# Adding expert rows to the residual in memory with an accumulating indirect DMA, in place of gathering and combining them at the end

**Profiler page.** How to read it: one execution, slowest core, us unless ns; L and a number is a source line. 1 busy time by engine, 2 the same in 40 slices (tenths; PEclk the granted TensorE clock), 3 DMA queues, 4 the chain that set the end, 5 groups by cost and what they waited for, 6 DMA issues and landing times.

```text
span 1467.5 us, 19395 instructions
## 1 busy us (share of the span) xinstructions
PE 1305.7 (89%) x6536; PEld 1037.9 (71%) x6536; DVE 919.1 (63%) x1389; ACT 688.6 (47%) x1084; POOL 109.0 (7%) x86
## 2 busy tenths in 40 slices
PE   1899999999996888999999963999999999999962
PEld 0679888888883555777878853777777777777730
DVE  3722111111016777666678877999999999999948
ACT  1611111221125766860021011888888888888722
POOL 0000000000000000000000000111111111111055
PEclk9999999999998999999999975999999999999986
DMA  9401122123229641003453276869951556196163
GB/s 355 160 29 58 37 50 58 57 101 108 90 97 331 221 180 59 1 30 101 129 196 117 110 281 233 334 245 398 393 222 66 220 223 235 57 376 228 54 226 132
DMA packets 115071, 241.98 MB, mean 165 GB/s; under 512 B 15893, under 2 KB 45333, under 8 KB 112969
## 3 DMA queue, kind: packets, MB, share of 16 engines
q1 hardware_dynamic: 98424, 195.99, 37.5%
q0 software_dynamic: 6192, 22.55, 4.5%
q10 hardware_dynamic: 10400, 22.71, 4.0%
HBM read 198.16 MB, written 43.06 MB: 164 GB/s over the span
## 4 chain that ended last, share of the span: by engine, by line
PE 81%; DVE 12%; DMA 2%; issue 2%; ACT 1%; ACTq 0%; DVEq 0%; SPq 0%; POOL 0%; POOLq 0%
PE ps L1410 19%; PE ps L1412 19%; PE ps L1411 19%; PE ps L1678 4%; PE ps L1679 3%; PE ps L1682 3%; PE ps L1491 2%; PE ps L1556 2%; DMA subc<-in_subln_w_dram 2%; PE ps L1516 1%; DVE hh L1320 1%; PE ps L1476 1%; PE ps L1542 1%; PE ps L1668 1%; PE ps L1377 1%
## 5 line engine op out<-in xcount | busy, mean ns | idle before, releaser
L1301 DVE TENSOR_TENSOR RL<-EXP,RH 128x1024 fp32r<-128x1024 f32 x312 | 367.6, 1220 | 9.9 <-ACT RH L837 7.7
L837 ACT CAST RH<-EXP 128x1024 fp32r x312 | 325.7, 1053 | 77.2 <-PE ps L1412 38.6
L969 DVE TENSOR_TENSOR WL<-WR,WH 128x2048 fp32r<-128x2048 f32 x20 | 45.8, 2291 | 234.3 <-ACT WH L707 234.3
L1410 PE MATMUL ps<-hTh,WH 128*128 128x512 f32 x480 | 187.9, 392 | 3.7 <-DVE hTl L984 3.7
L1411 PE MATMUL ps<-hTh,WL 128*128 128x512 f32 x480 | 187.7, 391 | 0.0
L1412 PE MATMUL ps<-hTl,WH 128*128 128x512 f32 x480 | 187.5, 391 | 0.0
L1410 PE MATMUL ps<-RH,xTh 128*128 128x512 f32 x416 | 162.9, 392 | 4.0 <-DVE RL L1301 4.0
L1412 PE MATMUL ps<-RL,xTh 128*128 128x512 f32 x416 | 162.7, 391 | 0.0
L1411 PE MATMUL ps<-RH,xTl 128*128 128x512 f32 x416 | 162.6, 391 | 0.0
L1410 PEld LDWEIGHTS ps<-hTh,WH 128*128 128x128 f32 x480 | 90.6, 189 | 23.0 <-issue 4.0
L1412 PEld LDWEIGHTS ps<-hTl,WH 128*128 128x128 f32 x480 | 90.7, 189 | 19.0
(11 more groups left out here) (292 smaller groups left out, 2229.7 us busy)
## 6 DMA issues: line engine op xcount, KB each, us to landing
EXP<-in_exp_w_dram SPq DMA_DIRECT2D x45, 2048.0 KB, 11.7
A<-in_ada_w_dram SPq DMA_DIRECT2D x8, 2048.0 KB, 13.2
WR<-in_w_in_dram SPq DMA_DIRECT2D x14, 1024.0 KB, 5.4
expert_rows<-ysb ACTq DMA_DIRECT2D x26, 512.0 KB, 4.5
gates<-gst ACTq DMA_DIRECT2D x32, 256.0 KB, 2.0
A<-in_ada_w_dram SPq DMA_DIRECT2D x8, 1024.0 KB, 10.7
expert_rows<-zero1k SPq DMA_DIRECT2D x4, 2048.0 KB, 17.8
gin<-gates SPq DMA_DIRECT2D x32, 256.0 KB, 2.8
```

The lines of the kernel that those rows point to most:

```text
L837: nc.scalar.copy(RH[ch % 4][:, :], EXP[:, bass.ds(off + ch * 1024, 1024)]).then_inc(chunk_hi, 1)
L969: v.tensor_tensor(WL[ci % 2][:, :], WR[ci % 2][:, :], WH[ci % 2][:, :].bitcast(F32), ALU.subtract).then_inc(w_lo, 1)
L1301: v.tensor_tensor(RL[ch % 4][:, :], EXP[:, bass.ds(off + ch * 1024, 1024)], RH[ch % 4][:, :].bitcast(F32), ALU.subtract).then_inc(chunk_lo, 1)
L1410: mm(out_, lh, rh, start=first, stop=False)
```

**Starting point.**

| what | value |
|---|---|
| median of three runs | 1473.06 us (1472.77 to 1478.87) |
| the profiled execution | 1469.62 us, span 1467.5 us |
| busy over the span: TensorE, VectorE, ScalarE, GpSimd | 89%, 63%, 47%, 7% |
| DMA, mean over the span | 165 GB/s |
| first product of the first expert block | 910.58 us |
| end of the last product of the last block | 1395.83 us |
| end of the last VectorE instruction | 1464.25 us |
| bytes set to zero in `expert_rows` by 4 DMAs | 8.4 MB |

**Reference program.**

```python
def moe(h, router_w, router_b, w1, w3, w2):
    e_idx, gate = route(ht, router_w, router_b)      # two experts and two weights per token
    ...
    def expert_block(args):
        xblk, e = args
        return (jax.nn.silu(xblk @ w1[e]) * (xblk @ w3[e])) @ w2[e]
    yb = lax.map(expert_block, (xb, blk_e)).reshape(P, D)
    y = jnp.zeros((T + 1, D), h.dtype).at[tok_buf].add(yb * w_buf[:, None].astype(h.dtype))
    return y[:T].reshape(B, S, D)

def reference(...):
    ...
        x = layer_norm(ALPHA * x + gate * y, ln_g[l, 0], ln_b[l, 0])
        shift, scale, gate = adaln(c, ada_w[l, 1], ada_b[l, 1])
        h = layer_norm(x) * (1.0 + scale) + shift
        y = moe(h, router_w, router_b, exp_w1[l], exp_w3[l], exp_w2[l])
        x = layer_norm(ALPHA * x + gate * y, ln_g[l, 1], ln_b[l, 1])
    return x
```

**Modification.** The residual tile is multiplied by ALPHA (on ScalarE) before it is stored to `moe_residual`, which gets 128 spare rows for the padding of blocks. A second small matmul at the start of the expert stage turns the routing weights into one value per row of each block. ScalarE applies it while it copies a block's rows from PSUM, GpSimd multiplies the rows by the column gate (VectorE for the last block), and GpSimd adds them to `moe_residual` by an indirect DMA with addition; the next one waits until it has landed. At the end SyncE loads the sums, one tile per DMA. The buffer `expert_rows`, the setting of it to zero, the final gathers, the diagonal matrices and their matmuls are gone, as are the two VectorE operations for gate and residual.

```diff
-        y_d = nc.dram_tensor("expert_rows", [MAXBLK * P, D], F32)
-        x2_d = nc.dram_tensor("moe_residual", [S, D], F32)
+        x2_d = nc.dram_tensor("moe_residual", [S + P, D], F32)
...
-                sp.dma_start(y_d[16 * P:MAXBLK * P, q * 256:(q + 1) * 256].rearrange("(a p) n -> p a n", p=P),
-                             zero1k[:, :].unsqueeze(1).to_broadcast([P, 16, 256])).then_inc(y_zero, 16)
+                sp.dma_start(x2_d[S:S + P, q * 256:(q + 1) * 256], zero1k[:, :]).then_inc(y_zero, 16)
...
+                    sp.wait_ge(x2_scaled, t)
                     sp.dma_start(x2_d[(t - 1) * P:t * P, :], X2[:, t - 1, :]).then_inc(x2_out, 16)
...
+            sp.wait_ge(idx_mm, 2)
+            sp.wait_ge(x2_out, 16 * NT)
+            for n_, dst in enumerate((gateA, gateB)):
+                sp.dma_start(dst[:, :], bass.AP(mod_d, (10 + n_) * BANK, [[0, P], [1, BANK]])).then_inc(gate_in, 16)
             nturn = sp.value_load(nturn_i[0:1, 0:1], min_val=NSLOT, max_val=NE)
...
-            sp.wait_ge(x2_out, 16 * NT)
-            for n_, src in enumerate((mod_d[10:12, :], ln_g[0, 1], ln_b[0, 1])):
-                row(comb_row(nturn, NT + n_), src, rowB_in)
-            x2r = EXP[:, bass.ds((nturn % NSLOT) * SLOT, NT * D)].rearrange("p (t d) -> p t d", t=NT)
-            sp.dma_start(x2r, x2_d.ap().rearrange("(t p) d -> p t d", p=P)).then_inc(x2_in, 16)
+            for n_, src in enumerate((ln_g[0, 1], ln_b[0, 1])):
+                row(comb_row(nturn, n_), src, rowB_in)
+            nblk = sp.value_load(nblk_i[0:1, 0:1], min_val=16, max_val=31)
+            wait_reg(y_out, nblk * 16)
+            for t in range(NT):
+                sp.dma_start(r2[:, t, :], x2_d[t * P:(t + 1) * P, :]).then_inc(r_in[t], 16)
             for t in range(NT):
                 sp.wait_ge(*((comb_out, t + 1) if t < NT - 1 else (comb_last, 1)))
-                sp.dma_start(out.rearrange("a (t p) d -> t p (a d)", p=P)[t], r2[:, t % 4, :]).then_inc(res_out[t % 4], 16)
+                sp.dma_start(out.rearrange("a (t p) d -> t p (a d)", p=P)[t], r2[:, t, :]).then_inc(res_out[t % 4], 16)
...
-            with pool.Fori(1, nblk + 1) as b:
-                pool.wait_ge(gathered, b * 16)
-                nc.gpsimd.tensor_copy(idx_c[:, 0:1], idx_u[:, bass.ds(b, 1)]).then_inc(idx_ok, 1)
-                pool.wait_ge(idx_ok, b + 1)
-                pool.wait_ge(xg_tr, b * 2)
-                pool.sem_inc(pool_go, 1)
-                gather(b)
-
-            pool.wait_ge(y_out, nblk * 16 + 16)
-            pool.wait_ge(gathered, nblk * 16 + 16)
-            pool.wait_ge(xg_tr, nblk * 2 + 2)
+            pool.wait_ge(wt_ok, 1)
+            nc.gpsimd.tensor_tensor(Bw[:, :, :, :], bsel[:, :, :].unsqueeze(2).to_broadcast([P, 16, 3, MAXBLK]),
+                                    wtri[:, :, :].bitcast(F32).unsqueeze(3).to_broadcast([P, 16, 3, MAXBLK]), ALU.mult).then_inc(bw_ok, 1)
+            pool.wait_ge(gathered, 16)
+            nc.gpsimd.tensor_copy(idx_c[:, 0:1], idx_u[:, 1:2]).then_inc(idx_ok, 1)
+            pool.wait_ge(idx_ok, 2)
+            pool.wait_ge(xg_tr, 2)
+            gather(1)
+
+            pool.wait_ge(y_a, 1)
+            nc.gpsimd.tensor_tensor(wcol[:, :], w96[:, 0, :], w96[:, 1, :], ALU.add).then_inc(wpool, 1)
+            nc.gpsimd.tensor_scalar(idx_f[:, :], w96[:, 2, :], padrow[:, 1:2], padrow[:, 0:1], ALU.mult, ALU.add).then_inc(wpool, 1)
+            pool.wait_ge(wpool, 2)
+            nc.gpsimd.tensor_copy(w96[:, 0, :], idx_u[:, :]).then_inc(wpool, 1)
+            pool.wait_ge(wpool, 3)
+            nc.gpsimd.tensor_tensor(idx_f[:, :], idx_f[:, :], w96[:, 0, :], ALU.add).then_inc(wpool, 1)
+            pool.wait_ge(wpool, 4)
+            nc.gpsimd.tensor_copy(idx_s[:, :], idx_f[:, :]).then_inc(wpool, 1)
+            pool.wait_ge(wpool, 5)
+            pool.wait_ge(x2_out, 16 * NT)
+            pool.wait_ge(y_zero, 64)
+            pool.wait_ge(gate_in, 32)
+
+            def scatter():
+                nc.gpsimd.indirect_dma_start(
+                    out=x2_d.ap(), out_offset=bass.IndirectOffsetOnAxis(ap=idx_sc[:, 0:1], axis=0), in_=ysb[:, :], in_offset=None,
+                    compute_op=ALU.add).then_inc(y_out, 16)
+
+            def add_rows(c, first=False):
+
+                pool.wait_ge(gathered, c * 16 + 32)
+                nc.gpsimd.tensor_copy(idx_c[:, 0:1], idx_u[:, c + 2:c + 3] if first else idx_u[:, bass.ds(c + 2, 1)]).then_inc(idx_ok, 1)
+                pool.wait_ge(idx_ok, c + 3)
+                pool.wait_ge(xg_tr, c * 2 + 4)
+                if not first:
+                    pool.sem_inc(pool_go, 1)
+                gather(c + 2)
+                if not first:
+                    pool.wait_ge(y_out, c * 16)
+                nc.gpsimd.tensor_copy(w_c[:, :], wcol[:, c:c + 1] if first else wcol[:, bass.ds(c, 1)]).then_inc(w_ok, 1)
+                pool.wait_ge(y_a, c + 2)
+                for n_, g_ in enumerate((gateA, gateB)):
+                    half = ysb[:, n_ * BANK:(n_ + 1) * BANK]
+                    nc.gpsimd.tensor_tensor(half, half, g_[:, :], ALU.mult).then_inc(wpool, 1)
+                nc.gpsimd.tensor_copy(idx_sc[:, :], idx_s[:, c:c + 1] if first else idx_s[:, bass.ds(c, 1)]).then_inc(wpool, 1)
+                pool.wait_ge(wpool, c * 3 + 8)
+                if not first:
+                    pool.sem_inc(pool_go, 1)
+                scatter()
+
+            add_rows(0, first=True)
+            last = pool.value_load(nblk_i[0:1, 1:2], min_val=15, max_val=30)
+            with pool.Fori(1, last) as c:
+                add_rows(c)
+
+            pool.wait_ge(y_out, last * 16)
+            nc.gpsimd.tensor_copy(w_c[:, :], wcol[:, bass.ds(last, 1)]).then_inc(w_ok, 1)
+            nc.gpsimd.tensor_copy(idx_sc[:, :], idx_s[:, bass.ds(last, 1)]).then_inc(wpool, 1)
+            pool.wait_ge(wpool, last * 3 + 6)
+            pool.wait_ge(y_gated, 2)
+            pool.wait_ge(gathered, last * 16 + 32)
             pool.sem_inc(pool_go, 1)
-
-            def rows_of(t):
-                for k in range(2):
-                    nc.gpsimd.indirect_dma_start(
-                        out=yg[:, t % 4, k, :], out_offset=None, in_=y_d.ap(),
-                        in_offset=bass.IndirectOffsetOnAxis(ap=slot_u[:, k, t:t + 1], axis=0)
-                    ).then_inc(comb_in[t % 4], 16)
+            scatter()
 
             nturn = pool.value_load(nturn_i[0:1, 0:1], min_val=NSLOT, max_val=NE)
-            for t in range(4):
-                rows_of(t)
-            for t in range(NT):
-                if t + 4 < NT:
-                    pool.wait_ge(comb_mm, t + 1)
-                    rows_of(t + 4)
-                if t >= 1:
-
-                    pool.wait_ge(comb_norm, t)
-                    R = r2[:, (t - 1) % 4, :]
-                    nc.gpsimd.tensor_tensor(R, R, comb_row(nturn, NT + 2), ALU.add).then_inc(comb_out, 1)
+            for t in range(NT - 1):
+                pool.wait_ge(comb_norm, t + 1)
+                nc.gpsimd.tensor_tensor(r2[:, t, :], r2[:, t, :], comb_row(nturn, 1), ALU.add).then_inc(comb_out, 1)
...
+                act.wait_ge(post_v, POST * t + 14)
+                nc.scalar.activation(X2[:, t, :], X2[:, t, :], ACT.Copy, scale=ALPHA).then_inc(x2_scaled, 1)
...
             def y_take(b):
 
                 act.wait_ge(chunk_used, b * NCH + NCH)
-                act.wait_ge(y_out, b * 16 + 16)
-                nc.scalar.copy(ysb[:, :], bank(5, BANK, 2)).then_inc(y_a, 1)
-
-            def y_send(b):
-
-                act.wait_ge(y_a, b + 2)
-                act.dma_start(y_d[b * P:(b + 1) * P, :] if isinstance(b, int) else y_d[bass.ds(b * P, P), :], ysb[:, :]
-                              ).then_inc(y_out, 16)
+                act.wait_ge(w_ok, b + 1)
+                nc.scalar.activation(ysb[:, :], bank(5, BANK, 2), ACT.Copy, scale=w_c[:, 0:1]).then_inc(y_a, 1)
...
                     if ch == 3 and not first:
                         y_take(b - 1)
-                    if ch == 5 and not first:
-                        y_send(b - 1)
+                    if ch == 1 and first:
+                        act.wait_ge(idx_mm, 2)
+                        nc.scalar.copy(w96[:, :, :].rearrange("p a b -> p (a b)"), bank(5, 3 * MAXBLK)).then_inc(y_a, 1)
...
-                nc.scalar.activation(wdiag[0][:, t, :], ident[:, :], ACT.Copy, scale=wk[:, 0, t:t + 1]).then_inc(comb_w, 1)
-            act.wait_ge(y_out, nblk * 16 + 16)
-            for t in range(NT):
-                nc.scalar.activation(wdiag[1][:, t, :], ident[:, :], ACT.Copy, scale=wk[:, 1, t:t + 1]).then_inc(comb_w, 1)
-
-            for t in range(NT):
+                act.wait_ge(comb, COMB * t + 4)
+                nc.scalar.activation(rstd[:, t:t + 1], rstd[:, t:t + 1], ACT.Sqrt).then_inc(comb_rs, 1)
                 act.wait_ge(comb, COMB * t + 6)
-                nc.scalar.activation(rstd[:, t:t + 1], rstd[:, t:t + 1], ACT.Sqrt).then_inc(comb_rs, 1)
-                act.wait_ge(comb, COMB * t + 8)
```

(116 more changed lines are left out.)

**Estimate beforehand.** TensorE was taken to bound the expert stage (busy 97.8 of 100 us), VectorE close behind at 91.8. From 1473 us, minus 25.5 at the tail, plus 5.5 before the experts, plus 2 in the blocks: 1455 us, range 1447 to 1470.

**After the run.** Change in run time: +0.77%.

The changed kernel takes 1484.4 us (median of 7, 1483.5 to 1487.6) against 1473.06 us before (median of 7 as well, 1470.0 to 1478.9); the ratio is 1.0077, with an interval of 1.006 to 1.0094. It is slower, by some 11 us.

The account below looks back on a forecast made before the run.

Parts of the forecast that it names:

- a gain of 25.5 us after the last expert block: After the last block: about 6 us from a shorter wait before the first tile, plus 19.6 us over eight tiles.
- a loss of 5.5 us before the first: Before the experts: SyncE waits for the new matmul and a long GpSimd product; first weight cast at 913.5, not 908.0.
- 2 us in the blocks: Expert blocks: GpSimd's multiplying (over 3 us a block) and second indirect DMA may slow VectorE; charged 2 us in all.
- 8% to spare: Expert stage: VectorE, busy 91.8 of 100 us, was said to have this slack, one reason to charge only 2 us.
- a ring of four chunks: Expert stage: VectorE's ring was named beside its spare time as a reason to charge only 2 us in all.
- The prediction's own rival: Blocks: GpSimd's gating and scatter slow VectorE's casts, TensorE waits 1.4 us in 25 blocks; 36 us, about 1489; slower 0.08.
- The pace at the end: Tiles after the last product: some 3.4 us each remains, just what GpSimd needs for the final addition (3.19 us).
- the two VectorE operations off the pace of each tile: Final tiles: two VectorE operations of 1.23 us leave each of eight tiles, a gain of 19.6 us.
- From the last product to the first tile: There 18.8 us of waiting gives way to 12.5: PSUM copy 1, last gating 1.4, scatter 7, first tile load 3.
- The store of the last tile: At the kernel's end: claimed to stay as it is.
- Setting 8.4 MB less to zero and scaling the residual: Scaling the residual and the zeroing of 8 MB were said to lie off the path.

**Why the prediction was wrong.**

The prediction was 1455 us, with a range up to 1470; measured were 1484.4 us. It had forecast a gain of 25.5 us after the last expert block, a loss of 5.5 us before the first and 2 us in the blocks. Measured were a gain of 16.1 us, a loss of 5.2 us and a loss of 24.7 us: the stretch from the first to the last product of the experts, called the expert stage below, grew from 485.3 to 510.0 us.

**The main cause** of the slower kernel is the pair of products by which GpSimd applies the column gate in every block. While a product runs, VectorE's subtraction that makes the low part of the expert weights (RL), which has two SBUF inputs, waits until the whole product is done, and the other way round; TensorE then waits for RL. With both products left out of the changed kernel, and everything else kept, the expert stage fell from 510.0 to 488.0 us and the kernel to 1462.7 us, which is 0.9933 of the time before. The Trainium skill says the same under "SBUF — State Buffer": by the section "Who interferes with whom", a VectorE instruction with two SBUF inputs contends with a GpSimd instruction that reads SBUF. By the section "SBUF: two separate sides", the one that starts first holds the shared port pair for its whole length and the other is fully blocked. This case's traces agree: the longest subtraction took 2320 ns, with a median of 1215 ns, and 1275 ns with the products gone; the products took 1.84 and 2.28 us (medians) where by itself one would take an estimated 1.2 us (half of an addition of twice the size, 2.34 us); TensorE's waits for RL inside the stage fell from 14.6 to 0.7 us.

**The step that failed: 2 us for the blocks.** The prediction said that GpSimd "may slow VectorE", but that VectorE has 8% to spare and a ring of four chunks, and charged 2 us. Measured were 24.7 us, 22.0 of them from the two products. Spare time was there, and it did absorb something, but the 2 us were not worked out from a load set against it. What counts is how long VectorE is held, that is, by how much its busy time in the stage exceeds the 440.4 us that it has without products, in the kernel before and in the changed one alike:

| kernel | VectorE held, us | stage longer by, us |
|---|---|---|
| changed, no product in the blocks | 0 | 0 (488.0) |
| changed, one product per block | 14.8 | 0.1 |
| before, two shorter products per block on a spare tile added, no scatter | 31.5 | 12.4 (over 485.3) |
| changed, two products per block | 42.6 | 22.0 |

Some 19 to 21 us of held time were absorbed (31.5 - 12.4 and 42.6 - 22.0), which is 0.8 us a block. Nearly all that came on top went into the stage: from the third row to the fourth 11.1 us more of hold went with 9.6 us more of loss, though these two rows stand on different kernels. The 8% would be 1.5 us of an 18.7 us block, but part of it is a wait that stays: before it multiplies by the second projection (`sig * bank(1)`) VectorE waits for TensorE's last product of the first eight chunks, 33.2 us in all before (1.28 us in each of 26 blocks) and still 15.0 us after (0.58 us). Two products hold it 1.7 us a block. That the ring of four chunks can shift such a hold but not make up for it when it comes in every block is argued; no run changed the ring. The prediction's own rival, in which GpSimd's gating and scatter slow VectorE's casts so that TensorE waits 1.4 us in each of 25 blocks, was the right mechanism, with the gating behind 22.0 of the 24.7 us. It had 36 us (1.4 x 25 is 35) where 22 to 25 came, and ending slower was given 8% as a chance. Its 1489 us lie near the measured 1484.4 us partly by luck, as it also took the gain elsewhere for 20 us where it was 10.9 (16.1 - 5.2).

The other 2.7 us of the stage (488.0 against 485.3 with no product at all) belong to what else was changed there, such as the scatter, the index copies and the scaling copy. The runs don't split them further. With a scatter without addition in place of the accumulating one the stage stayed at 510.2 us, so they are not the price of the addition.

**The pace at the end was mis-sized.** The prediction took the two VectorE operations off the pace of each tile, which left 3.4 us, and found that GpSimd's final addition, with 3.19 us, would still fit. Measured were 4.75 us a tile. The 3.19 us already held a wait: alone, the addition takes 2.34 us, and VectorE's centring (subtracting the mean and multiplying by the norm's weight), 1.28 us alone, waits for it and takes 3.15 us. With the additions left out a tile took 2.88 us and the stretch from the last product to the end 42.5 us in place of 55.6. So taking two VectorE operations from each tile brought 10.5 us (52.9 us from the first tile to the end before, 42.4 after) where 19.6 were counted: the centring now falls into the addition.

**What held.** From the last product to the first tile 12.5 us were predicted and 13.2 measured, against 18.8 before; in it the scatter took 6.4 us where 7 were estimated. The store of the last tile stayed as it was. The start of the experts moved by 5.2 us where 5.5 were predicted, by the way that was named. SyncE, which lets the first weights through, now waits for the new matmul: against the matmul that builds the token lists it was free 4.0 us later than before (913.1 - 897.6 against 906.0 - 894.5), and two DMA issues and what stands behind them took 1.1 us more. One part of that way was wrong: GpSimd's product ahead of the new matmul ended at 907.2, 2.3 us before the matmul started, which ran right behind the transposes of the gathered rows. A VectorE instruction of 0.28 us on the way to the turn tables (which expert's weights come when) stood 3.32 us beside that product, but the tables were ready 0.95 us before the new matmul ended, so this hold cost nothing. This is read from the traces; no run varied it. Setting 8.4 MB less to zero and scaling the residual on ScalarE moved nothing that can be told from the 4 us by which the executions differ there.

**What to carry to other kernels.**

Before work is moved to an idle GpSimd, look at what VectorE runs at that moment: if it reads two SBUF tensors, much of the GpSimd time is added to VectorE's, not laid beside it (two products, an estimated 1.2 us each from the 2.34 us of an addition of twice the size, held VectorE 1.7 us a block). Compare the time held with the slack per turn of the loop after taking off the waits that VectorE can't give up; below it the move is free (one product: 0.1 us), above it nearly every microsecond counts (two products: 22 us). A duration read beside a busy partner engine, like 3.19 us here for an addition of 2.34 us, may hold a wait and is no capacity. When work is inserted into a queue for an experiment, what stands behind it must be kept on time too, or the run prices that instead.

**What the runs showed of the hardware.**

- The exclusion depends on the operation. In the kernel before, VectorE's statistics of a tile, with one SBUF input, ran inside GpSimd's addition (1422.83 to 1424.12 in 1421.82 to 1425.01) and took 1.29 us for two, against 1.26 us with no addition about. The centring, with two, went from 1.28 to 3.15 us. One SBUF input is no assurance: a `tensor_scalar` of 128x32 with one took 3.32 us beside a GpSimd product (its row starts 0.5 us ahead of the product's and ends with it, at 907.2), and 0.28 us in the kernel before.
- Tiny GpSimd instructions wait as well: a copy of 128x1 behind the two products, beside VectorE's subtractions of 1.215 us, took 1.18 us in each block. With the products left out the same copy took 0.60 us, and after the last block 0.18 us.
- An indirect scatter of 128 rows of 4 KB with addition let the next step start 6.4 us after its issue, without addition 3.4 us (the last scatter, one execution each).
- In the kernel before with two GpSimd products per block put so that the next gather came late (two placements), the granted clock of the stage was 0.95 and 0.94 of 2.4 GHz, against 1.00: TensorE idled up to 4.8 us per block, and its busy time in the stage rose from 473.9 to 499.5 and 500.9 us for the same 2184 matmuls. With the same products and no late gathers it was 482.3 us at 0.99. So the stage lost more (79 and 81 us) than the 62 and 63 us of these waits.
